# One block for projection, attention, state space part and retrieval, with pieces run between projection groups

## The chip, the cores and the metric

The kernel runs on all 8 cores of one Trainium2 chip. Each core computes one eighth of the tokens of both batches (128 of the 1,024 sample tokens, 32 of the 256 prompt tokens) and repeats what its tokens need of the others. The metric is the device time of the slowest core in microseconds (us), a median over runs.

## The reference, cut to what is computed

```python
def trunk(x, ...):
    hm = rms_norm(x, norm_mix_w)
    x = x + parallel_mixer(hm, w_in, rpb, conv_w, ..., w_out)
    hf = rms_norm(x, norm_ffn_w)
    x = x + peer_ffn(hf, w_query, sub_keys, expert_u, expert_v)
    return rms_norm(x, norm_final_w)

def parallel_mixer(h, ...):
    q, k, v, z, xbc, dt_raw = split(h @ w_in)
    att = neighbourhood_attention(q, k, v, rpb)       # 8 heads of 64, window 8 x 16
    ssd = ssd_bidirectional(xbc, z, dt_raw, ...)      # conv of 5 taps, silu, two scans, gate, norm
    return concat(att, ssd) @ w_out

def peer_ffn(h, ...):                                  # per token and head
    s = scores of query halves against 2 x 128 keys
    idx, gate = top 16 of the 16 x 16 pairs, softmax
    act = gelu(h . expert_u[idx]) * gate
    return sum(act * expert_v[idx])                    # 8 heads x 16 experts of 2 x 1024 f32
```

## The kernel before, in words

Four blocks follow one another, with a barrier of all engines and a clearing of semaphores between them; each has its own tiles and its own PSUM.

`project_in` computes the normalised input times `w_in` for 25 blocks of 128 output columns (`BLOCKS`): dt, four x, two B, two C, four each of z, q, k, v. Weights and input are split into a high and a low fp32r part, and each block takes three products (`PRODUCTS`) for each of 8 slices of the inner dimension (L271). x, B and dt cover 1,344 token columns (three matmuls of 448), k and v 884 (two of 442), C, z and q 256 (one). VectorE makes the low part of each weight block (`w_low`, L390), scales each result out of PSUM (L400), and runs the depthwise convolution, five passes over 1,344 columns for each x and B block (L417, L419); the first two blocks wait for nothing but their inputs, since the norm is applied to results (reciprocal of the norm in one instruction of 1,344 columns, L487). The logarithm and exponential of dt (`softplus`, L427 to L453) are some twenty small steps.

`attention` has ten units: eight heads of the sample and two units of four heads each of the prompt. A unit is `score` (L577, L578), bias and maximum, exponential, division, `turn` (L594, transposes of the probabilities), `weigh` (L606) and a copy into `mixT`. PE runs `score(n+2)`, `turn(n)`, `weigh(n-1)` in a loop.

`ssd` transposes nine chunks of x and B (L806), forms the decays, sums the states (`states`, L850) and, in a second block, the outputs (L966, L970), the gate and the norm. It starts the output projection with the state space half (L1032). SP issues `w_out` and ten of the 16 blocks of `w_query` there (L958).

`project_out_and_peer` finishes the output projection of the sample tokens, normalises (`x_norm`), transposes (L1153), computes the queries of one head (L1166), its scores (L1177) and the top 16 (`first_half`, `second_half`). Then POOL gathers expert rows, 128 rows of 8 KB to a gather (L1139), 160 gathers in all into a ring of eight slots: the first four lie in `pr_rows`, the others in the place of `w_out` and wait for the prompt's projection. For each gather VectorE takes a dot product (L1390), ScalarE makes a diagonal weight (L1282), and PE adds the weighted rows to `y` (L1194, `spread_pick`), which frees the slot. The prompt's output projection, 16 matmuls, stands on PE between the scores of the first unit and the first `spread_pick`; VectorE's `x_norm(1)` stands ahead of the first dot product. Queries and scores of later units are computed between the picks. The last gather is followed by a short chain: dot, weight, spread, last norm (L1416 to L1421), store.

## Time and profile before

| | |
|---|---|
| device time, median of 3 runs | 898.04 us (893.1 to 901.1) |
| span of the profiled execution, slowest core (core 4) | 894.6 us |
| spans of all cores | 874.8 to 894.6 us |
| PE, VectorE, ScalarE, POOL busy | 82%, 56%, 28%, 26% |
| moved by DMA | 207.79 MB, of which gathers 167.78 MB |
| largest shares of the chain that ended last | gathers 23%, PE 17%, issue 7% |

The page is of core 4. A stretch of the span is read by which engine is busy all through it; a busy share over the whole span hides that different engines fill different stretches. The granted TensorE clock is given as a share of 2.4 GHz.

### The profile page before, as it was taken

To read this page: it belongs to the slowest core of one execution; us is meant where nothing else is said; L and a number is where in the kernel's file an instruction comes from. 1 tells how busy PE (TensorE), PEld (TensorE's weight loads), DVE (VectorE), ACT (ScalarE), POOL (GpSimd) and SP (SyncE) were. 2 spreads that over 40 slices of the span, in tenths; PEclk is the share of its full clock that TensorE was granted. 3 is DMA by queue.
4 is the path that set the end of the run, shared out by engine and by line. 5 is a ranking of instruction groups with operands and counts; after the bars stand their busy time and mean duration, and the time that the engine had idled before them with its cause. 6 is when DMAs were issued, how large, how long until landed. Compare 5 with 4: busy or idle time off the path is not lost.

```text
span 894.6 us, 8499 instructions; the slowest of 8 cores (874.8 to 894.6 us)
## 1 busy us (share of the span) xinstructions
PE 736.7 (82%) x2713; PEld 459.5 (51%) x2713; DVE 498.4 (56%) x1355; ACT 251.0 (28%) x602; POOL 229.5 (26%) x183
## 2 busy tenths in 40 slices
PE   5899999999898997987877787868787877667676
PEld 4789999999755574554333333423143333223211
DVE  5889814665334344476464655556474755656454
ACT  6332221122233432232213222322223231222233
POOL 3400000000000400034333434334433335334440
PEclk9999989999958789989789998989888988888989
DMA  7511101223216007699999999999999999999994
GB/s 231 177 61 48 48 23 48 71 64 119 72 41 224 25 1 239 256 310 338 305 326 335 346 341 330 342 333 342 335 334 339 338 317 336 338 336 337 341 351 191
DMA packets 35516, 207.79 MB, mean 232 GB/s; under 512 B 5104, under 2 KB 5360, under 8 KB 14736
## 3 DMA queue, kind: packets, MB, share of 16 engines
q0 software_dynamic: 23040, 167.78, 55.0%
q1 hardware_dynamic: 12432, 39.48, 13.4%
q8 instruction: 21, 0.34, 0.2%
q14 instruction: 23, 0.19, 0.1%
HBM read 206.59 MB, written 0.66 MB: 232 GB/s over the span
## 4 chain that ended last, share of the span: by engine, by line
DMA 23%; PE 17%; issue 7%; POOL 5%; ACT 4%; DVE 4%; POOLq 0%; DVEq 0%
DMA pr_rows<-in_experts,pr_idx 12%; PE y_s L1194 12%; DMA w_out<-in_experts,pr_idx 11%; DVE pr_junk L1390 3%; POOL pr_rows L1139 3%; POOL w_out L1139 2%; ACT pr_a L1276 2%; PE y_p L1032 2%; PE y_p L1194 1%; PE y_s L1032 1%; ACT pr_diag L1282 1%; PE pr_q_ps L1166 1%; ACT pr_a L1273 1%; ACT L1273 0%; PE pr_s_ps L1177 0%
## 5 line engine op out<-in xcount | busy, mean ns | idle before, releaser
L1194 PE MATMUL y_s<-w_out,pr_diag 128*128 128x512 f32 x256 | 136.5, 694 | 56.3 <-ACT pr_diag L1282 56.3
L1194 PE MATMUL y_s<-pr_rows,pr_diag 128*128 128x512 f32 x256 | 136.0, 692 | 41.3 <-ACT pr_diag L1282 41.3
L1390 DVE SCALAR_TENSOR_TENSOR pr_junk<-w_out,hf 128x1024 f32<-128x1024 f32 x80 | 97.5, 1225 | 112.5 <-DMA w_out<-in_experts,pr_idx 112.5
L1139 POOL DMA_INDIRECT pr_rows<-in_experts,pr_idx x80 | 101.2, 1265 | 215.2 <-PE y_s L1194 83.1
L1390 DVE SCALAR_TENSOR_TENSOR pr_junk<-pr_rows,hf 128x1024 f32<-128x1024 f32 x80 | 97.0, 1225 | 82.2 <-DMA pr_rows<-in_experts,pr_idx 81.6
L1139 POOL DMA_INDIRECT w_out<-in_experts,pr_idx x80 | 97.3, 1216 | 150.6 <-PE y_s L1194 102.8
L1194 PEld LDWEIGHTS y_s<-w_out,pr_diag 128*128 128x128 f32 x256 | 55.8, 224 | 129.2 <-issue 67.5
L271 PE MATMUL pi_acc<-pi_h_hi,pi_w_hi 128*128 128x448 f32 (+2 forms) x376 | 105.3, 357 | 13.4 <-ACT pi_w_hi L344 9.9
L1194 PEld LDWEIGHTS y_s<-pr_rows,pr_diag 128*128 128x128 f32 x256 | 55.2, 221 | 117.8 <-issue 67.0
L271 PE MATMUL pi_acc<-pi_h_lo,pi_w_hi 128*128 128x448 f32 (+2 forms) x376 | 104.2, 354 | 0.1
L271 PE MATMUL pi_acc<-pi_h_hi,pi_w_lo 128*128 128x448 f32 (+2 forms) x376 | 103.5, 352 | 0.0
L271 PEld LDWEIGHTS pi_acc<-pi_h_hi,pi_w_hi 128*128 128x128 f32 x376 | 72.0, 193 | 19.1 <-ACT pi_w_hi L344 9.9
L271 PEld LDWEIGHTS pi_acc<-pi_h_lo,pi_w_hi 128*128 128x128 f32 x376 | 72.4, 193 | 5.2 <-issue 0.7
L271 PEld LDWEIGHTS pi_acc<-pi_h_hi,pi_w_lo 128*128 128x128 f32 x376 | 72.1, 192 | 5.0 <-DVE pi_w_lo L390 0.5
L344 ACT ACTIVATE pi_w_hi<-pi_wraw 128x1024 fp32r<-128x1024 f32 x25 | 26.5, 1059 | 116.9 <-PE pi_acc L271 116.9
L1273 ACT ACTIVATE pr_a<-pr_dots 128x4 f32<-128x4 f32 (+2 forms) x46 | 9.3, 203 | 167.0 <-DVEq L1393 166.9
L551 POOL COPY at_vpT<-vT 128x256 f32<-128x256 f32 x4 | 1.4, 394 | 205.4 <-POOLq L124 205.4
L1244 ACT ACTIVATE pr_qT<-pr_q_ps 128x160 f32<-128x160 f32 (+2 forms) x18 | 5.2, 287 | 137.9 <-PE pr_q_ps L1166 137.9
L1194 PE MATMUL y_p<-pr_rows,pr_diag 128*32 128x512 f32 x64 | 33.1, 677 | 11.4 <-ACT pr_diag L1282 11.4
L1282 ACT ACTIVATE pr_diag<-consts,pr_a 128x128 f32<-128x128 f32 x128 | 41.1, 390 | 1.1
L1194 PE MATMUL y_p<-w_out,pr_diag 128*32 128x512 f32 x64 | 32.0, 652 | 9.7 <-ACT pr_diag L1282 9.7
L419 DVE SCALAR_TENSOR_TENSOR xcT<-pi_xp,pi_taps,xcT 128x1344 f32<-128x1344 f32 x24 | 38.9, 1619 | 0.8
(252 smaller groups left out, 859.0 us busy)
## 6 DMA issues: line engine op xcount, KB each, us to landing
pi_wraw<-in_w_in SPq DMA_DIRECT2D x25, 512.0 KB, 3.4
xcT<-in_xT SPq DMA_DIRECT2D x8, 672.0 KB, 5.5
wq_late<-in_w_query SPq DMA_DIRECT2D x10, 512.0 KB, 16.9
w_out<-in_w_out SPq DMA_DIRECT2D x8, 512.0 KB, 7.3
bias<-in_bias_s SPq DMA_DIRECT2D x8, 288.0 KB, 2.9
wq<-in_w_query SPq DMA_DIRECT2D x4, 512.0 KB, 9.4
pr_rows<-in_experts,pr_idx POOLq DMA_INDIRECT x80, 10.2
w_out<-in_experts,pr_idx POOLq DMA_INDIRECT x80, 10.1
```

The source lines that it names most:

```text
L271: mm = pe.matmul(acc[:, acc_at(b), s * 512:s * 512 + tn], w[i][:, b % 2, k * P:(k + 1) * P], hT[j][:, k, t0:t0 + tn], start=(k + n == 0), ...
L344: act.activation(w[0][:, b % 2], wraw[:, b % WB], ACT.Copy).then_inc(w_hi, 1)
L419: ins = dve.scalar_tensor_tensor(out, xp[:, j:j + width], tap[j], out, ALU.mult, ALU.add)
L1032: mm = pe.matmul(y[:, h * 512:(h + 1) * 512], mixT[:, k, u * P:(u + 1) * P], w[:, k, h * 512:(h + 1) * 512], start=(k == 0), stop=(k == KD ...
L1139: pool.indirect_dma_start(out=rows(p), out_offset=None, in_=experts, in_offset=bass.IndirectOffsetOnAxis(ap=idx[:, n, j:j + 1], axis=0), b ...
L1166: mm = pe.matmul(q_ps[:, i % 2, 0:hi], wq_at(b)[:, k * P:(k + 1) * P], hT[:, k, 0:hi], start=(k == 0), stop=(k == KD - 1))
L1194: mm = pe.matmul(y[u][0:m, h * 512:(h + 1) * 512], diag[:, p % RING, 0:m], rows(p)[:, D + h * 512:D + (h + 1) * 512], start=(n == same[0] ...
L1244: act.activation(qT[:, b, lo:hi], q_ps[:, i % 2, lo:hi], ACT.Copy).then_inc(q_ready, 1)
L1273: own.link(act.activation(a[:, n, js[0]:js[-1] + 1], dots[:, n, js[0]:js[-1] + 1], ACT.Gelu))
L1276: own.add(act.activation(a[:, n, j:j + 1], a[:, n, j:j + 1], ACT.Copy, scale=gate[:, n, j:j + 1]))
L1282: act.activation(diag[:, p % RING, 0:m], eye, ACT.Copy, scale=a[:, n, j:j + 1]).then_inc(diag_ready, 1)
L1390: own.add(dve.scalar_tensor_tensor(junk[:, p % 2], rows(p)[:, 0:D], 1.0, hf[:, u], ALU.mult, ALU.mult, accum_out=dots[:, n, j:j + 1]))
```

## The change

There is one block with one set of semaphores; every tile has a hand-given address (`AT`). The projections are cut into 55 groups of one PSUM bank each (`GROUPS`), in another order: B, dt, x, C, z, then v, k, q four times. The first nine groups (B0, B1, dt) run by thirds of the columns while the input arrives, each third with its own norm. dt takes two products of three (`DT_PRODUCTS`). k and v take one group of 256 and two of 296 columns. After group g from 9 on, PE runs the pieces that hand-written tables put there: transposes, state sums, decays, outputs of the state space part, and score, turn and weigh of attention units 0 to 6 (of 6, weigh comes after the groups). Units 7 and 8 follow the last group, in turns with pieces of the sample's output projection. Attention unit 9 (a prompt unit), the prompt's output projection and its norm come after `peer_score(1)` on PE and after `gates(0)` on VectorE, where the first gathers may already run; seven slots of the ring are free from the start, and the eighth and all reused ones wait. Four blocks of `w_query` are loaded before, twelve after `x_norm(1)` (`hf_ready` 2). VectorE and ScalarE follow the same group numbers. State sums are formed for 128 columns at a time (72 matmuls of 128 columns in place of 36 of 256). Queries and scores between the picks come four picks later.

```diff
-BLOCKS = [("dt", 0), ("x", 0), ("v", 0), ("x", 1), ("v", 1), ("x", 2), ("v", 2), ("x", 3), ("v", 3), ("B", 0),
-          ("z", 0), ("k", 0), ("B", 1), ("z", 1), ("k", 1), ("C", 0), ("q", 0), ("k", 2), ("C", 1), ("q", 1),
-          ("z", 2), ("q", 2), ("k", 3), ("z", 3), ("q", 3)]
+DT_PRODUCTS = [(0, 0), (0, 1)]
+BLOCKS = [("B", 0), ("B", 1), ("dt", 0), ("x", 0), ("x", 1), ("x", 2), ("x", 3), ("C", 0), ("C", 1),
+          ("z", 0), ("z", 1), ("z", 2), ("z", 3), *((kind, i) for i in range(4) for kind in "vkq")]
...
+GROUPS = [(b, s) for s in range(3) for b in range(3)]
+GROUPS += [(b, s) for b in range(3, NB) for s in range(1 if BLOCKS[b][0] in "Czq" else 3)]
+NG = len(GROUPS)
+FIRST_G = [min(g for g, (x, _) in enumerate(GROUPS) if x == b) for b in range(NB)]
+LAST_G = [max(g for g, (x, _) in enumerate(GROUPS) if x == b) for b in range(NB)]
+BANKS = [4, 5, 2, 3, 0, 1, 4, 5, 2] + [(g + 1) % 2 for g in range(9, NG)]
+W_SLOT = {b: LAST_G[b - 3] + (4 <= b <= 8) for b in range(3, NB)}
+W_SLOT[4], W_SLOT[5] = 10, 11
...
+SCORE_AT = {34: 0, 37: 1, 41: 2, 44: 3, 46: 4, 49: 5, 52: 6}
+TURN_AT = {36: 0, 39: 1, 43: 2, 46: 3, 48: 4, 51: 5, 54: 6}
+WEIGH_AT = {38: 0, 42: 1, 45: 2, 47: 3, 50: 4, 53: 5}
...
+X_AT, X_REST_AT, STATES_AT = {15: 0, 18: 1, 21: 2, 25: 3}, {16: 0, 19: 1, 22: 2, 26: 3}, {17: 0, 20: 1, 23: 2, 27: 3}
...
+            for b in range(6, NB):
+                w_block(b)
+                if b == 18:
+                    sp.wait_ge(decayed, 3)
+                    for n in range(BIAS):
+                        bias_table(n)
+                if b == 20:
+                    sp.wait_ge(y_done, 2)
+                    for k in range(HALF_K, KD):
+                        sp.dma_start(wo[:, k], w_out[k]).then_inc(wo_in[k], 16)
+                if b == 21:
+                    bias_table(3)
+                if b == 22:
+                    bias_table(4)
+                    for k in range(HALF_K):
+                        sp.dma_start(wo[:, k], w_out[k]).then_inc(wo_in[k], 16)
+            sp.dma_start(xo[:], x_own).then_inc(rows_in, 16)
+            sp.wait_ge(t_taken, t_count(("yn", "p")))
+            sp.dma_start(wrow_ffn[:], rows_bcast(norm_ffn, D)).then_inc(rows_in, 16)
+            bias_table(5)
...
+            bias_table(6)
+            bias_table(7)
+            sp.wait_ge(summed, NG)
+            sp.wait_ge(taken, NG)
+            for b in range(2):
+                sp.dma_start(wq_at(b), w_query[b]).then_inc(wq_in[b], 16)
+            sp.dma_start(keys_T[:], keysT).then_inc(tables_in, 16)
+            bias_table(8)
+            bias_table(9)
+            for b in range(2, 4):
+                sp.dma_start(wq_at(b), w_query[b]).then_inc(wq_in[b], 16)
+            sp.wait_ge(h_turned, 4)
+            sp.wait_ge(hf_ready, 2)
+            for b in range(4, 2 * HEADS):
+                sp.dma_start(wq_at(b), w_query[b]).then_inc(wq_in[b], 16)
+            sp.wait_ge(p_scored, NU)
...
+            for p in range(PICKS):
+                n, j = divmod(p, TOPK)
+                if j % (TOPK // 2) == 0:
+                    pool.wait_ge(idx_ready, 2 * n + j // (TOPK // 2) + 1)
+                if p == RING - 1:
+                    pool.wait_ge(h_turned, 4)
+                    pool.wait_ge(hf_ready, 2)
+                if p >= RING:
...
+            for s_ in range(3):
+                startup(s_)
+            for g in range(9, NG):
+                project(g)
+                if g == 10:
                     dt_by_token()
+                if g == 11:
+                    turn_conv("B", 0, 0)
+                    turn_conv("B", 0, 1)
...
+                if g == 13:
+                    turn_conv("B", 1, 0)
+                    turn_conv("B", 1, 1)
...
+                if g in X_AT:
+                    turn_conv("x", X_AT[g], 0)
+                    turn_conv("x", X_AT[g], 1)
+                if g in X_REST_AT:
+                    turn_conv("x", X_REST_AT[g], 2)
+                if g in STATES_AT:
+                    states(STATES_AT[g])
+                if g in (23, 24, 25):
+                    decay_sums(g - 23)
+                if g == 25:
+                    own_products()
+                if g == 28:
+                    turn_z()
+                if g == 29:
+                    y_off(0)
+                    y_diag(0)
+                if g == 31:
+                    y_off(1)
+                    y_diag(1)
+                if g in V_AT:
+                    turn_v(V_AT[g])
...
+                if g in (39, 40):
+                    if g == 39:
+                        pe.wait_ge(y_taken, 2)
+                    project_out(0, g - 39, range(HALF_K, KD))
+                if g in WEIGH_AT:
+                    weigh(WEIGH_AT[g])
+                if g in TURN_AT:
+                    turn(TURN_AT[g])
+                if g in SCORE_AT:
+                    score(SCORE_AT[g])
+            weigh(6)
+            project_out(0, 0, [0])
+            project_out(0, 1, [0])
+            score(7)
+            project_out(0, 0, [1])
+            project_out(0, 1, [1])
+            score(8)
+            project_out(0, 0, [2])
+            project_out(0, 1, [2])
+            turn(7)
+            turn(8)
+            weigh(7)
+            weigh(8)
+            project_out(0, 0, [3], True)
+            project_out(0, 1, [3], True)
+            turn_h(0)
+            pe.wait_ge(tables_in, 16 * (CONSTS - 1))
+            query(0)
+            query(1)
+            peer_score(0)
+            query(2)
+            query(3)
+            peer_score(1)
+            score(9)
+            turn(9)
+            weigh(9)
+            pe.wait_ge(o_ready, NU - 1)
+            for half in range(2):
+                project_out(1, half, [4, 5, 6, 7, 0, 1, 2, 3], True)
+            turn_h(1)
+            for n in range(NU):
+                for j in range(TOPK):
+                    spread_pick(n * TOPK + j)
+                    if n + 2 < NU:
+                        if j in (7, 11):
+                            for i in query_half(n + 2, j // 4 - 1):
...
+            for s_ in range(3):
+                for k in range(KD):
+                    x_low(s_, k)
+                    if s_ == 0 and k < 2:
+                        w_low(k)
+                    if s_ == 0 and k == 4:
+                        w_low(2)
+                    if s_ and k == 4:
+                        variance(s_ - 1)
+                    if s_ and k == KD - 1:
+                        inverse(s_ - 1)
+                        dve.wait_ge(filled, 2)
+                        for g in range(3 * s_ - 3, 3 * s_):
+                            evict(g)
+            w_low(3)
+            variance(2)
+            dve.wait_ge(var, 3)
+            dve.memset(yb[:, 0], 0.0).then_inc(cleared, 1)
+            inverse(2)
+            evict(6)
+            evict(7)
+            dve.wait_ge(consts_in, 32)
+            convolve("B", 0)
+            evict(8)
+            for g in range(9, NG):
+                evict(g)
+                for b in range(4, NB):
+                    if W_SLOT[b] == g:
+                        w_low(b)
+                if g == 9:
+                    convolve("B", 1, (0, 1))
+                if g == 10:
+                    convolve("B", 1, (2, 3, 4))
+                if g == 11:
+                    softplus_in()
+                    convolve("x", 0, (0, 1))
+                if g == 12:
+                    softplus_out()
+                    convolve("x", 0, (2, 3, 4))
+                if g == 14:
+                    convolve("x", 1, (0, 1))
+                if g == 15:
+                    token_weights()
...
+            take(6)
+            bias_and_max(7)
+            norm_probs(7)
+            bias_and_max(8)
+            norm_probs(8)
+            take(7)
+            take(8)
+            dve.wait_ge(rows_in, 64)
             x_norm(0)
+            dve.wait_ge(tables_in, 16 * (CONSTS - 1))
             first_half(0)
             second_half(0)
             gates(0)
+            bias_and_max(9)
+            norm_probs(9)
+            take(9)
```

## Rows read from the trace of the kernel before

**Rows 1.** The page, 40 slices of the span: DMA share in tenths.
```profile
DMA  7511101223216007699999999999999999999994
```
**Rows 2.** Stretches of core 4: length; busy of each engine, count; clock; DMA share; GB/s.
```profile
0.00:240.00 240.00, 225.27 (x1183) 206.82 (x1183) 146.63 (x132) 65.53 (x60) 19.29 (x11) 0.98 0.27 87
240.00:294.00 54.00, 47.10 (x232) 30.88 (x232) 22.91 (x52) 19.04 (x46) 1.42 (x4) 0.68 0.36 121
...
338.00:366.00 28.00, 24.77 (x89) 13.75 (x90) 11.24 (x20) 4.30 (x12) 0.00 (x0) 0.88 0.91 302
```
**Rows 3.** Timeline of core 4, first and fifth gather; start us, length us, instruction.
```profile
378.80 1.23 POOL L1139 DMA_INDIRECT pr_rows<-in_experts,pr_idx  x1 [69.45 <-DVE pr_idx L1335]
...
387.48 1.00 POOL L1139 DMA_INDIRECT w_out<-in_experts,pr_idx  x1 [3.48 <-PE y_p L1032]
```
**Rows 4.** Timeline of core 4, VectorE: the last dot product.
```profile
882.49 1.23 DVE L1390 SCALAR_TENSOR_TENSOR pr_junk<-w_out,hf 128x1024 f32<-128x1024 f32 x1 [1.23 <-DMA w_out<-in_experts,pr_idx]
```
**Rows 5.** Longer stretches of core 4, columns as in rows 2.
```profile
360.00:372.00 12.00, 10.79 (x52) 6.86 (x50) 3.83 (x7) 2.69 (x7) 0.00 (x0) 0.91 1.01 405
...
520.00:640.00 120.00, 91.41 (x254) 39.67 (x254) 66.95 (x238) 33.59 (x110) 48.08 (x38) 0.89 1.00 337
```
**Rows 6.** Span and mean clock by core, one of the eight.
```profile
core 1: 884.5 us, clock 0.919
```
**Rows 7.** Timeline of core 1, POOL: its first gather.
```profile
363.72 1.23 POOL L1139 DMA_INDIRECT pr_rows<-in_experts,pr_idx  x1 [68.06 <-DVE pr_idx L1335]
```
**Rows 8.** Timeline of core 4, PE: projection matmuls of 448 and of 256 columns.
```profile
150.51 0.78 PE L271 MATMUL pi_acc<-pi_h_hi,pi_w_hi 128*128 128x448 f32 x3
151.13 0.78 PE L271 MATMUL pi_acc<-pi_h_lo,pi_w_hi 128*128 128x448 f32 x3
...
232.94 0.28 PE L271 MATMUL pi_acc<-pi_h_hi,pi_w_hi 128*128 128x256 f32 x1
233.06 0.28 PE L271 MATMUL pi_acc<-pi_h_lo,pi_w_hi 128*128 128x256 f32 x1
```
**Rows 9.** Timeline of core 4, PE: weigh at low clock; first and last of a unit at high.
```profile
262.96 2.59 PE L606 MATMUL at_oT<-at_probsT,at_v 128*64 128x128 f32 x10
...
277.30 1.13 PE L577 MATMUL at_scores<-kT,qT 64*128 64x512 f32 x2
...
279.22 1.45 PE L606 MATMUL at_oT<-at_probsT,at_v 128*64 128x128 f32 x10
```
**Rows 10.** Timeline of core 4, PE: six transposes, then four state matmuls (two records each).
```profile
317.81 0.82 PE L806 MATMUL s_t_ps<-consts,xcT 128*128 128x128 f32 x6
318.47 1.89 PE L850 MATMUL s_st<-s_xw,s_b 128*128 128x256 f32 x8
```
**Rows 11.** Groups by line and shape: the prompt's output projection.
```profile
L1032 PE MATMUL y_p<-w_out,mixT 128*128 128x512 f32 x32 | 13.9, 593 | 0.0
```
**Rows 12.** Timeline of core 4, VectorE: reciprocal of the norm, one convolution's taps.
```profile
55.65 8.55 DVE L487 RECIPROCAL pi_rstd<-pi_rstd 128x1344 f32<-128x1344 f32 x1 [1.60 <-ACT pi_rstd L369]
...
70.36 6.58 DVE L419 SCALAR_TENSOR_TENSOR xcT<-pi_xp,pi_taps,xcT 128x1344 f32<-128x1344 f32 x4
```
**Rows 13.** Timeline of core 4, VectorE: norms of both batches, gates, first dot product.
```profile
366.11 0.69 DVE L1399 TENSOR_TENSOR xo<-xo,y_s 128x512 f32<-128x512 f32 x1 [1.95 <-PE y_s L1032]
...
383.30 0.23 DVE L1382 TENSOR_SCALAR pr_gate<-pr_ex,pr_den 128x16 f32<-128x16 f32 x1
...
386.72 0.69 DVE L1399 TENSOR_TENSOR xo<-xo,y_p 128x512 f32<-128x512 f32 x1 [1.87 <-PE y_p L1032]
...
392.56 1.23 DVE L1390 SCALAR_TENSOR_TENSOR pr_junk<-pr_rows,hf 128x1024 f32<-128x1024 f32 x1
```
**Rows 14.** DMA issues: count, size, median us to landing.
```profile
wq_late<-in_w_query SPq DMA_DIRECT2D x10, 512.0 KB, 16.9
```
**Rows 15.** A stretch of core 4, columns as in rows 2.
```profile
248.00:276.00 28.00, 27.31 (x84) 17.22 (x83) 10.86 (x21) 7.97 (x21) 0.00 (x0) 0.50 0.13 37
```
**Rows 16.** Timeline of core 4, PE: the wait ahead of that stretch.
```profile
245.80 0.87 PE L627 MATMUL at_turned<-consts,vT 128*64 128x128 f32 x4 [2.00 <-ACT at_v L699]
```

More of the change, by code:

```diff
@@ new lines, in y_off @@
+            def y_off(q):
+                at, n = own_columns(KINDS[q])
+                pe.wait_ge(st_taken, 4)
+                pe.wait_ge(decayed, 3)
+                if q:
+                    pe.wait_ge(off_taken, 1)
+                for d in range(2):
+                    for g in range(2):
+                        mm = pe.matmul(off_ps[0:n, d, g * 256:(g + 1) * 256], cT[:, g, at:at + n],
+                                       state[:, q, d, g * 256:(g + 1) * 256], start=True, stop=True)
+                mm.then_inc(off_done, 1)
@@ new lines, in project_out @@
+            def project_out(q, half, ks, done=False):
+                for k in ks:
+                    pe.wait_ge(wo_in[k], 16)
+                    if k >= HALF_K:
+                        pe.wait_ge(t_taken, t_count(("yn", KINDS[q])))
+                    elif q == 0:
+                        pe.wait_ge(o_ready, unit_of_head(2 * k + 1) + 1)
+                    else:
+                        pe.wait_ge(o_ready, UNITS.index(("p", k // 2)) + 1)
+                    first, last = (HALF_K, HALF_K - 1)
+                    mm = pe.matmul(y[q][:, half * 512:(half + 1) * 512], mixT[q][:, k],
+                                   wo[:, k, half * 512:(half + 1) * 512], start=(k == first), stop=(k == last))
+                if done:
+                    mm.then_inc(projected, 1)
@@ new lines, in spread_pick @@
+            def spread_pick(p):
+                n, j = divmod(p, TOPK)
+                kind, i = UNITS[n]
+                u_, m_ = (0, CH_S) if kind == "s" else (1, CH_P)
+                same = [x for x in range(NU) if UNITS[x][0] == kind]
+                pe.wait_ge(diag_ready, p + 1)
+                if p == 0:
+                    pe.wait_ge(x_added, 4)
+                for h in range(2):
+                    mm = pe.matmul(y[u_][0:m_, h * 512:(h + 1) * 512], diag[:, p % RING, 0:m_],
+                                   rows(p)[:, D + h * 512:D + (h + 1) * 512],
+                                   start=(n == same[0] and j == 0), stop=(n == same[-1] and j == TOPK - 1))
+                mm.then_inc(spread, 1)
@@ new lines, in _ @@
+            act.wait_ge(tables_in, 16 * (CONSTS - 1))
+            turned_out(0)
+            x_norm(0)
+            queries_out([0, 1])
+            scores_out(0)
+            queries_out([2, 3])
+            scores_out(1)
+            exps(0)
+            exp(9)
+            probs_out(9)
+            turned_out(1)
+            x_norm(1)
+            for n in range(NU):
+                for g in range(len(PARTS[n])):
+                    weights(n, g)
+                    done = whole(n, g)
+                    if n == NU - 1 and done == 1:
+                        last_norm(0)
+                    if n == NU - 1 and g == len(PARTS[n]) - 1:
+                        act.activation(neg[0:CH_P], ssq_ffn[0:CH_P, 1:2], ACT.Sqrt)
+                    if done == 2 and n + 1 < NU:
+                        exps(n + 1)
+                    if n + 2 < NU:
+                        if done in (1, 2):
+                            queries_out(query_half(n + 2, done - 1))
+                        if done == 3:
+                            scores_out(n + 2)
@@ L384, in _ @@
+            last_norm(1)
         @block.vector
```

2009 lines of the change are left out of this document (994 added, 1015 removed).

## The prediction

> **What bounds the kernel now.** I read the page's slices first. Up to slice 17 the DMA share is mostly below three tenths, then it stands at nine or more to the end [rows 1]. So the span has two parts with different limits. The table by stretches shows the first: PE is busy 225 of the first 240 us, 47 of the next 54, and 25 of the 28 ahead of 366 [rows 2]. PE bounds the projections, and after them the attention and the state space part as well; the barriers between the blocks are small beside it. The second part begins with the first gather, issued at 378.8 us [rows 3], and its last dot product starts at 882.5 us [rows 4]. In between the DMA engines are busy without a break at about 337 GB/s [rows 5]; PE at 76% and VectorE at 56% of that stretch follow. A gather moves 128 rows of 8 KB, 1.05 MB, so 3.11 us at that rate; 160 of them take 498 us of the 503.7 us between the two rows. From there 12.1 us remain to the end of the span of 894.6.
>
> The sum to change is therefore: first gather F, plus the DMA work behind it, plus 12.1 us. The profiled span of 894.6 us lies 3.4 us below the median of the runs, 898.0, and I add that 3.4 at the end.
>
> The list of cores warns of one thing: core 4 took 894.6 us, core 1 884.5 [rows 6], and core 1 issued its first gather at 363.7 us, 15 us earlier [rows 7]. The difference is the clock: on core 4 PE waited 2.0 us for ScalarE [rows 16] and then had half the clock (1.2 GHz) for 28 us although it was busy 27 of them, and had 2.4 GHz again by 277 [rows 9, 15]. Matmul work there took nearly twice as long, 2.59 against 1.45 us for one `weigh` [rows 9]. The metric is the slowest core, so such an episode is in it.
>
> **The change part by part: the front.** All of this is PE work, and putting pieces between projection groups takes nothing of it away: one PE runs both. What can be gained is matmuls that go, waits of PE, and the half clock.
>
> Projections. Three matmuls of 448 columns start 0.62 us apart, one of 256 0.115 us after the last [rows 8]: 0.207 and 0.115 us, 0.45 ns a column; 296 columns should take 0.134. A group is 24 matmuls: 4.96 us (448), 2.78 (256), 3.2 (296). From group 9: twelve of x, 59.5 us; ten of C, z, q, 27.8; eight blocks of v and k at 9.2, 73.4. Together 160.7 us.
>
> Start. Nine groups ahead of that: six of 24 matmuls and three of 16 (dt) are 192 by 0.207, 39.7 us, and three sums of squares 2.3. PE began at 10 us before; now the first product needs a low weight part too (1.2 us), but a smaller piece of the input. I take 11 us, so group 9 begins at 53 us.
>
> Pieces, at full clock. A transpose is 0.82 us by 6; 62 of x and B take 8.5, 28 of v 3.8 [rows 10]. A state matmul of 256 columns is 1.89 by 4; of 128 columns I take what a matmul of `weigh` of that width takes, 1.45 by 5, less overlap 0.27, so 72 are 19.6 us against 15.7 before [rows 9, 10]. dt transposes and sums 5.2, decays 4.1, products, z, outputs and their transposes 8.7, by the same rates. Eight attention units at 3.3 us (277.30 to 280.67, less overlap) and one prompt unit, by its columns, of 2.1: 28.5 [rows 9]. The sample's output projection, as the prompt's, 13.9 [rows 11]. Sum 92.3 us.
>
> Waits. VectorE must do, after the norm of the third part (0.4 of a reciprocal of 8.55: 2.9 us), two evictions and the whole first convolution (6.58 and 0.92 us) before it evicts the dt group [rows 12]. From 53 us that is about 67.5; PE, after groups 9 and 10 at 63, stands before `dt_by_token` until then: 4.5 us. The softplus chain (7.5 us of small steps) comes after two more half convolutions and holds `dt_sums` for 3; `states(2)` waits for a half convolution in front of `x_tokens`, 3.5. Behind the last group units 7 and 8 hang on a chain score, bias, exp, norm, turn, weigh with only six output matmuls to fill it: about 8. Together 19 us. Zero such waits is the lower bound, 40 us the upper (each of the 46 groups losing half a microsecond at a semaphore besides).
>
> Sum: 53 + 160.7 + 92.3 + 19 = 325 us for the end of the sample's projection. From there to the first gather it was 12.7 us (366.1 to 378.8) [rows 3, 13]; the two halves now end close together, so 13. F would be 338. For clock episodes and small issue gaps I add 12 (core 4 lost 15 [rows 6, 7]; fp32r groups between the pieces should make episodes shorter): F = 350 us, bounds 330 to 372. Before: 378.8. Gain 29 us on the slowest core, only some 14 against core 1.
>
> **The change: behind the first gather.** Two things are moved here, and both are paid.
>
> First, the dot products start later. Before, gates of unit 0 were done 4.7 us after the first gather and the first dot started 13.8 after it [rows 3, 13]. Now VectorE, after the same gates, takes bias and maximum of unit 9 (0.9), waits for its exponential with a table load (2.0), divides (0.5), PE turns and weighs (2.5 with ScalarE's copy), and only then, in PE's order, come 16 matmuls of 13.9 us [rows 11], then the norm chain of 5.9 us (386.7 to 392.6 before) [rows 13]. That is 4.7 + 5.9 + 13.9 + 5.9, 30 us, and PE has stood idle for some 7 us, so 2 us for a low clock: first dot at F + 32. Seven gathers are free to run under it, 22 us. The DMA queues then run empty from about F + 24 to F + 33.5, when the loads issued behind the norm set in. Before, only four were free, and the fifth was issued 8.7 us after the first [rows 3], while four take 12.4: no gap. This costs 9.5 us.
>
> Second, twelve blocks of `w_query`, 6.3 MB [rows 14], and 0.5 MB of the last norm's weights move from a stretch in which DMA had room to one in which it has none. At the 337 to 405 GB/s of the two stretches [rows 5] that is 17 to 20 us; I take 19. It is nothing only if the gathers leave room, and their DMA share of 1.00 [rows 5] says no. The Trainium skill ("DMA: Bandwidth & Descriptors", Issuing engines are not separate DMA queues) says that transfers of all issuing engines run on the same 16 DMA engines and interleave. By that rule the bytes add, and the sum stays; were SP's loads free, it would be 19 us less.
>
> Sum: restart at F + 33.5; 153 gathers by 3.11, 476 us; 19; and 4 of the 6 us by which the old stretch exceeded its bytes: last landing at F + 532.5, against F + 503.7. Cost 29 us. Later query positions (four picks, 12 us of gathers) are hidden: scores are needed a whole group of four gathers later.
>
> Total: 350 + 532.5 + 12.1 = 894.6, plus 3.4: **898 us**. Gain and cost cancel.
>
> **The rivals.** (A) The forecast, front 29 shorter, back 29 longer: 898, and 889 to 907 us with the small terms off by a few us each. Chance 0.42.
>
> (B) Faster. PE finds each piece ready, waits shrink from 19 to 6, and dense work keeps the clock high on all cores: F = 326 to 330, and the total 874 to 878. For it: PE was busy 225 of 240 us wherever projections ran, at clock 0.98 [rows 2]. Against: VectorE's convolutions of 7.5 us stand in front of evictions that PE needs within 5. It decides if F is below 341. Chance 0.28.
>
> (C) Slower, by the clock. One wait of 2.0 us cost core 4 half the clock for 28 us [rows 15, 16]. The new stream has waits of 3 to 8 us at four places; half-clock stretches of 26 to 50 us beyond those in my 12 us add half their length: F = 363 to 375, total 911 to 923. Against: fp32r groups between the pieces. It decides from 18 us of such stretches more than I allowed. Chance 0.18.
>
> (D) Slower, by the order behind the gathers: the prompt's 16 matmuls run wholly at half clock (27.8 us) behind PE's idle stretch, the dots start at F + 45, and the DMA gap is 22 us: 911. Chance 0.07.
>
> (E) The interleaving gives nothing: PE waits as much between groups as it did at the barriers, F = 375, total 923. Chance 0.05.
>
> **How the numbers follow.** About 1% (9 us) is what a measurement of this kernel can tell from no change. Faster by more than that is B, 0.28; slower C, D and E, 0.30; within it A, 0.42. The bounds of F (330 to 372) with a back of 520 to 545 and its ends span 866 to 933; cut to 874 (the lower end of B) and 920 (inside C and E) they leave about 0.2 outside. A's own range is 889 to 907.
>
> **What would show it.** Right: first gather near 350 us on the slowest core, 335 to 345 on others; a PE wait of some 4.5 us near 63 us before the dt transposes; PE nearly all busy up to 310; a DMA gap of 7 to 11 us about 24 us after the first gather; then 1.00 to the end with last dot 526 to 538 after the first gather; cores closer together than 20 us. Wrong: a first gather before 335 or after 365; no gap and a back part that is not longer (then loads were hidden); DMA share under 0.95 between 450 and 850, which would mean that PE or VectorE, not DMA, sets the pace.

## The result, and the profile after

| | before | after |
|---|---|---|
| device time, median of 4 runs | 899.57 us (893.1 to 953.03) | 925.6 us (923.81 to 926.44) |
| ratio to before | | 1.031 (95% interval 1.0256 to 1.0363) |
| span of the profiled execution, core 4 | 894.6 us | 921.8 us |
| first gather F, by core | 359.6 to 378.8 | 351.1 to 359.8 |
| F to last dot, core 4 | 503.7 us | 550.2 us |
| F to last dot, median of the cores | 506.6 us | 547.1 us |

Medians here and below are over all runs, disturbed ones too, which the intervals leave out.

The change makes the kernel 3% slower; the forecast was 898 us, with a range of 874 to 920. F is the start of a core's first gather. The time up to F is called the front, the time from F to the start of the last dot product the back. Core 4 is the slowest of both profiles: its front is 19.4 us shorter, its back 46.5 us longer. The page of the changed kernel, DMA share in tenths, answers to [rows 1]; the core lines to [rows 6]:

```profile
DMA  9422002233531052799999997999999999999994
```
```profile
core 1: 919.9 us, clock 0.894
...
core 4: 921.8 us, clock 0.884
```

The timeline of core 4, POOL and then VectorE, answers to [rows 3, 4, 13]:

```profile
359.43 1.20 POOL L528 DMA_INDIRECT rows_a<-in_experts,idx  x1 [175.55 <-DVE idx L1486]
...
367.53 1.01 POOL L528 DMA_INDIRECT rows_a<-in_experts,idx  x1 [0.30 <-issue]
391.48 1.29 POOL L528 DMA_INDIRECT rows_b<-in_experts,idx  x1 [22.94 <-DVE hf L1561]
397.64 1.00 POOL L528 DMA_INDIRECT rows_a<-in_experts,idx  x1 [4.88 <-PE yb L869]
```
```profile
390.66 1.23 DVE L1541 SCALAR_TENSOR_TENSOR junk<-rows_a,hf 128x1024 f32<-128x1024 f32 x1
...
909.62 1.23 DVE L1541 SCALAR_TENSOR_TENSOR junk<-rows_b,hf 128x1024 f32<-128x1024 f32 x1 [1.22 <-DMA rows_b<-in_experts,idx]
```

Seven gathers are issued from 359.4 us on, then POOL stands for 22.9 us until the prompt's norm is done; the first dot product starts at F + 31.2. The stretches of core 4 (columns as in [rows 2]) show what DMA does then, and later, at 550 to 570 us, where PE computes the queries of the prompt unit (unit 4):

```profile
370.00:380.00 10.00, 10.00 (x21) 4.24 (x20) 1.38 (x2) 0.00 (x0) 0.00 (x0) 0.83 0.99 318
380.00:390.00 10.00, 5.64 (x20) 2.50 (x18) 1.82 (x5) 3.41 (x7) 0.00 (x0) 0.85 0.51 204
390.00:400.00 10.00, 6.99 (x12) 3.07 (x13) 9.25 (x44) 4.12 (x12) 2.71 (x3) 0.64 0.66 202
...
550.00:560.00 10.00, 6.87 (x26) 4.18 (x26) 3.97 (x7) 4.02 (x12) 0.60 (x2) 0.71 0.78 316
560.00:570.00 10.00, 7.99 (x30) 3.41 (x30) 4.39 (x33) 2.70 (x10) 4.85 (x4) 0.84 0.69 226
...
520.00:640.00 120.00, 90.02 (x258) 42.12 (x259) 67.55 (x269) 28.35 (x99) 42.16 (x35) 0.83 0.94 314
```

From 380 to 400 us DMA moves some 200 GB/s in place of 318. From 520 to 640 us its share is 0.94, where before it was 1.00 [rows 5]. The timelines of four engines of core 4 show what went on in the dip at 550 us:

```profile
546.24 1.23 DVE L1541 SCALAR_TENSOR_TENSOR junk<-rows_b,hf 128x1024 f32<-128x1024 f32 x1 [1.17 <-DMA rows_b<-in_experts,idx]
```
```profile
548.52 3.65 PE L837 MATMUL sc<-hT,wq 128*128 128x32 f32 x32
```
```profile
550.43 0.20 ACT L1107 ACTIVATE qyP<-sc 128x32 f32<-128x32 f32 x1 [8.04 <-PE sc L837]
...
554.85 1.28 ACT L1145 ACTIVATE diag<-consts,a 128x128 f32<-128x128 f32 x4
```
```profile
559.88 1.95 POOL L528 DMA_INDIRECT rows_a<-in_experts,idx  x1 [9.39 <-PE yb L869]
```

VectorE has the last dot product of a group of four at 547.4. ScalarE has to copy the results of PE's queries first, in the order of its program, waits 8.0 us for them, and makes the diagonal weights only at 554.9; PE's spreads start at 555.3, and POOL has stood for 9.4 us when they free a slot. The whole back of core 4 as one stretch, first of the kernel before, then of the changed one:

```profile
378.80:882.49 503.69, 383.95 (x976) 171.56 (x975) 290.53 (x1078) 135.77 (x438) 198.49 (x160) 0.88 0.98 334
```
```profile
359.43:909.62 550.19, 399.40 (x1003) 176.62 (x1004) 291.87 (x1084) 137.31 (x453) 196.69 (x160) 0.84 0.96 318
```

Length times rate is 168 MB before and 175 MB after. Length times the share that is not busy is about 10 and 22 us of idle time; stretches of 10 us give it more finely, 10.7 and 24.5. The busy time is then 493.0 and 525.7 us, at 341 and 333 GB/s. So of the 46.5 us, 20 are 6.9 MB more, 13 a lower rate and 14 idle time. It is not shown that the lower rate comes from the change. Before, core 4 and its neighbour had the best rate of the eight (the others 335 to 338 GB/s), and the changed kernel has 333 to 336 on all cores; but in later profiles, on two chips, b_later has 336 to 344 and the changed kernel 336 to 342.

The waits of PE on core 4 from 40 to 370 us (us in total, times, longest):

```profile
PE sc L783 <- DVE probs L1453: 7.4, 1, 7.4
PE yb L601 <- DVE adt_btw L1363: 5.1, 1, 5.1
PE yb L642 <- DVEq L1390: 4.4, 1, 4.4
PE yb L595 <- DVE dtT L1304: 3.8, 1, 3.8
PE tr L783 <- DVE probs L1453: 1.7, 1, 1.7
```

The first is unit 9 behind the gathers (`turn(9)`); the next are `dt_sums`, `states(2)` and `dt_by_token`, and the last belongs to units 7 and 8. Ahead of these, PE waited until 13.2 us for its first product.

### The profile page after: what moved, and what is told of

It reads as the page before. It is cut to its first block, busy times and chain, and to the rows that moved or that the text cites. A ratio compares the mean times of both kernels' runs of the same rounds, so it can differ in the third digit from the quotient of the medians.

```text
span 921.8 us, 9182 instructions; the slowest of 8 cores (908.6 to 921.8 us)
## 1 busy us (share of the span) xinstructions
PE 724.6 (79%) x2971; PEld 460.5 (50%) x2971; DVE 501.5 (54%) x1417; ACT 263.1 (29%) x679; POOL 240.4 (26%) x195
## 4 chain that ended last, share of the span: by engine, by line
PE 49%; DMA 25%; DVE 9%; issue 7%; ACT 5%; POOL 4%; SPq 0%; POOLq 0%; DVEq 0%; ACTq 0%
DMA rows_b<-in_experts,idx 23%; PE acc L548 17%; PE yb L869 13%; POOL rows_a L528 4%; PE sc L837 3%; PE acc L869 2%; PE tr L548 2%; DVE junk L1541 2%; PE yb L642 2%; PE acc L722 2%; ACT a L1139 2%; DVE xcb L1320 1%; PE sc L548 1%; DMA bias<-in_bias_s 1%; ACT diag L1145 1%
## 5 line engine op out<-in xcount | busy, mean ns | idle before, releaser
L869 PE MATMUL yb<-rows_a,diag 128*128 128x512 f32 x448 | 257.4, 738 | 120.0 <-ACT diag L1145 120.0
L528 POOL DMA_INDIRECT rows_a<-in_experts,idx x140 | 174.3, 1245 | 485.8 <-PE yb L869 227.9
L1541 DVE SCALAR_TENSOR_TENSOR junk<-rows_a,hf 128x1024 f32<-128x1024 f32 x140 | 170.4, 1227 | 175.7 <-DMA rows_a<-in_experts,idx 175.2
L869 PEld LDWEIGHTS yb<-rows_a,diag 128*128 128x128 f32 x448 | 103.2, 237 | 261.8 <-ACT diag L1145 134.1
L548 PE MATMUL acc<-hA_hi,w_hi 128*128 128x256 f32 (+2 forms) x352 | 113.4, 322 | 0.0
L548 PE MATMUL acc<-hA_lo,w_hi 128*128 128x256 f32 (+2 forms) x352 | 108.9, 309 | 0.0
L548 PE MATMUL acc<-hA_hi,w_lo 128*128 128x256 f32 (+2 forms) x344 | 105.9, 308 | 0.0
L548 PEld LDWEIGHTS acc<-hA_hi,w_hi 128*128 128x128 f32 x352 | 66.7, 189 | 3.8 <-issue 2.2
L548 PEld LDWEIGHTS acc<-hA_lo,w_hi 128*128 128x128 f32 x352 | 66.8, 190 | 2.0 <-issue 0.9
L548 PEld LDWEIGHTS acc<-hA_hi,w_lo 128*128 128x128 f32 x344 | 65.1, 189 | 1.1
L1541 DVE SCALAR_TENSOR_TENSOR junk<-rows_b,hf 128x1024 f32<-128x1024 f32 x20 | 24.5, 1226 | 38.2 <-DMA rows_b<-in_experts,idx 38.1
L528 POOL DMA_INDIRECT rows_b<-in_experts,idx x20 | 22.4, 1119 | 32.4 <-DVE hf L1561 22.9
```

The source lines that it names most:

```text
L528: pool.indirect_dma_start(out=rows(p), out_offset=None, in_=experts, in_offset=bass.IndirectOffsetOnAxis(ap=idx[:, n, j:j + 1], axis=0), b ...
L548: mm = pe.matmul(bank_of(g)[:, 0:n], w[wi][:, b % WR, k * P:(k + 1) * P], moving(g, hj, k), start=(k + i == 0), stop=(k == KD - 1 and i == ...
L869: mm = pe.matmul(y[u_][0:m_, h * 512:(h + 1) * 512], diag[:, p % RING, 0:m_], rows(p)[:, D + h * 512:D + (h + 1) * 512], start=(n == same[ ...
L1541: own.add(dve.scalar_tensor_tensor(junk[:, p % 2], rows(p)[:, 0:D], 1.0, hf[:, u_], ALU.mult, ALU.mult, accum_out=dots[:, n, j:j + 1]))
```

## Experiments

Each kernel ran on one chip beside the kernel before, but not all on the same chip: b_later, b_later_loads, a_early and a_noload ran on one, a_same, a_front, a_gap and a_combo on a second, the others below the two first profiles on a third. "Back" is the median of the eight cores of a profile. It compares better between chips than the time, since the front varies with the granted clock (below), and the back hardly does: in b_later_loads the two cores at 0.77 and 0.79 from 110 to 160 us have 524.1 and 527.9 us, the others 521.8 to 527.0. Two profiles of the changed kernel gave 547.1 and 544.3 us, so a difference under 3 us says little.

| kernel | time, median | before beside it | back | DMA idle in it |
|---|---|---|---|---|
| before (first profile) | | | 506.6 | 6 to 11 |
| changed (first profile) | | | 547.1 | 19 to 29 |
| b_later | 909.1 | 895.3 | 505.7 | 9 to 14 |
| b_later_loads | 912.0 | 895.3 | 525.5 | 9 to 14 |
| changed, again (a_same) | 932.6 | 895.2 | 544.3 | 23 to 31 |
| a_early | 929.0 | 895.3 | 536.4 | 17 to 25 |
| a_noload | 923.9 | 895.3 | 530.9 | 32 to 41 |
| a_front | 924.5 | 895.2 | 545.7 | 18 to 31 |
| a_gap | 927.1 | 895.2 | 535.1 | 12 to 25 |
| a_spread | 932.4 | 892.1 | 542.9 | 17 to 26 |
| a_combo | 903.8 | 895.2 | 525.6 | 11 to 17 |
| a_combo2 | 904.0 | 892.1 | 524.0 | 8 to 13 |

**One part alone, in the kernel before: late positions, then late loads.**

```diff
-                        if j in (3, 7):
+                        if j in (7, 11):
-                        if j == 11:
+                        if j == 15:
```

> The kernel before with one part of the change alone: the queries of a later unit are computed after picks 7 and 11 of a unit (before: 3 and 7), their scores after pick 15 (before: 11), on PE and on ScalarE. Computes the same. Forecast's step (later positions are hidden): device time within 3 us of before, first gather to last dot product still 504 to 509 us. Rival (positions cost: in the changed kernel VectorE waits for scores and the DMA share dips at 550 to 570 us): 4 to 10 us slower, idle time of the DMA engines between the first gather and the last dot product 15 to 25 us in place of 7 to 14.

ScalarE's copies move with them. Back 505.7 against 506.6 us: hidden, as forecast. The times scatter too much to say it (896.9 to 957.7 us, beside 891.7 to 932.8). The second kernel adds this:

```diff
-                loads += [(wq_late[:, b], w_query[WQ + b], wq_in[WQ + b]) for b in range(WQ_LATE)]
...
+            sp.wait_ge(hf_ready, 2)
+            for b in range(WQ, 2 * HEADS):
```

> As b_later, and besides blocks 4 to 15 of w_query are loaded only behind the norm of both batches, as in the changed kernel (before: ten of them during the state space part, two at the start of the last block). 6.3 MB more move behind the first gathers. Bytes theory: 17 to 20 us slower than b_later, DMA busy time between first gather and last dot 18 to 20 us more, bytes there 175 to 176 MB in place of 169. Rival (loads hidden in what the gathers leave): within 3 us of b_later. Second rival (the blocks come late and PE waits for them ahead of the spreads, so the ring stands): over 24 us slower than b_later, the excess as DMA idle time in the first 60 us behind the first gather.

Back 525.5, 19.8 us more than b_later. The whole back of core 2, of b_later and then of b_later_loads:

```profile
363.60:869.40 505.80, 373.31 (x976) 166.88 (x975) 290.97 (x1078) 135.39 (x438) 196.54 (x160) 0.90 0.98 332
```
```profile
364.70:889.50 524.80, 377.62 (x976) 169.36 (x975) 290.69 (x1078) 135.58 (x438) 192.06 (x160) 0.88 0.98 332
```

The same share and rate over 19 us more, that is 168 and 174 MB: idle time did not grow. So the loads cost their bytes, within a microsecond of the forecast's 19; the ratio to the kernel before is 1.018 (1.010 to 1.025). The Trainium skill ("DMA: Bandwidth & Descriptors", Issuing engines are not separate DMA queues) says that SP's and POOL's transfers share the 16 DMA engines; these 19.8 us agree.

**The changed kernel with its positions back.**

```diff
-                        if j in (7, 11):
+                        e = 4 if n else 0
+                        if j + e in (7, 11):
```

> The changed kernel with one part undone: from unit 1 on, queries after picks 3 and 7 and scores after pick 11, as before the change (unit 0 keeps 7, 11 and 15, since its blocks of w_query are just being loaded). Computes the same. Positions cost: 5 to 10 us faster than the changed kernel (915 to 921 us), no dip of the DMA share at 550 to 570 us. Positions hidden: within 3 us of the changed kernel, and the dip stays, so that the four queries of the prompt unit themselves or something else makes it.

Back 536.4 against 544.3 in the changed kernel run again (a_same). Core 2 of a_early, then of a_same:

```profile
369.20:906.40 537.20, 391.26 (x1003) 173.05 (x1004) 291.81 (x1084) 137.28 (x453) 199.33 (x160) 0.87 0.97 326
```
```profile
369.40:914.00 544.60, 399.81 (x1004) 176.78 (x1005) 291.88 (x1083) 137.69 (x453) 186.11 (x160) 0.85 0.96 321
```

The same bytes, and some 7 us less of idle time by the cores' medians. The time, 929.0 us where 915 to 921 was expected, does not show this: all eight first gathers stand at 364 to 372 us there. Positions that cost nothing in the kernel before cost 8 us here.

The dip at 550 to 570 us was expected to go, and only half of it did. Core 2 of a_early:

```profile
550.00:560.00 10.00, 6.57 (x31) 2.91 (x30) 4.10 (x8) 4.09 (x11) 4.94 (x4) 0.99 0.76 245
```

By the mean of the cores the idle time from F + 180 to 210 is 5.5 us in a_same; in a_early 3.0 us are left, from F + 170 to 210. The rest of the gain lies in smaller dips later.

**Without the twelve loads.** The queries use blocks 0 to 3 of `w_query` in place of 4 to 15, so the output is another; as many gathers move as many bytes.

```diff
-            for b in range(4, 2 * HEADS):
-                sp.dma_start(wq_at(b), w_query[b]).then_inc(wq_in[b], 16)
+                b = b % 4
```

> The changed kernel without the twelve late loads: queries use blocks 0 to 3 of w_query in place of 4 to 15, so that the output is another and the picked rows too; as many gathers of as many bytes. Bytes theory: 19 to 21 us faster than the changed kernel (904 to 907 us), DMA busy time behind the first gather down by 19 us, idle time unchanged. Rival (loads were hidden): within 3 us of the changed kernel. Second rival (late blocks held up queries and ring as well): 25 to 35 us faster, DMA idle time down by 6 us or more as well.

Back 530.9, only 13.4 us less than a_same, where I had expected 19 to 21. The time, 923.9 us, is 9 below a_same where 904 to 907 was expected; its first gathers stand at 364 to 373 us. Busy time fell by 21 us, but idle time rose by 10. A stretch of core 4 (its F is 366) shows where:

```profile
386.00:416.00 30.00, 18.03 (x41) 7.67 (x40) 20.18 (x90) 9.86 (x27) 6.43 (x5) 0.85 0.54 191
```

Fourteen of 30 us are empty. In the first 60 us behind F the idle time is 18 to 20 us here, 10 to 12 in the changed kernel. The late loads are issued with the first dot (from 390.7 us on core 4 of the changed kernel), when only the eighth slot is free, and fill the last 8 us of a hole that is really some 17 us long (19 to 20 less the 2 to 3 us in which the first gathers start up). So the loads taken out alone give back less than they cost, since part of the hole they filled stands open.

**The changed kernel beside its parts.**

> The changed kernel itself, beside its variants on one chip. The two variants of it so far (a_early, a_noload) had a granted clock of 0.80 on all eight cores from 110 to 160 us, where the first profile of the changed kernel had 1.00, and first gathers at 364 to 373 us in place of 351 to 360. If that comes from the chip or the hour, this run shows it too on such a chip, and first gather to last dot is still 541 to 550 us. If it came from the edits, this run has 1.00 and first gathers at 351 to 360 us.

The edits are not the cause: six of eight cores of the unedited kernel have the low clock (below), and F is 366.6 to 373.3 on them, 352.3 and 357.7 on the other two. Back 544.3.

**The waits for dt and states.** Besides this, `STATES_AT` has 24 in place of 23.

```diff
                     turn_conv("B", 1, 1)
-                    dt_sums()
                 if g == 14:
                     turn_conv("B", 1, 2)
+                    dt_sums()
```

> The changed kernel with two pieces of PE one group later: the dt sums behind group 14 in place of 13 (PE waited 5.1 us for VectorE's softplus there) and states(2) behind group 24 in place of 23 (4.4 us). Computes the same. Theory that these two waits and the low clock behind them are what the front lacks: first gather 9 to 14 us earlier than in the changed kernel, the time too. Rival (VectorE is what paces this stretch, the wait moves to the next group): under 3 us, and waits of the same length stand at the projection groups.

The waits of PE on core 4 from 40 to 370 us:

```profile
PE sc L783 <- DVE probs L1453: 7.4, 1, 7.4
PE yb L595 <- DVE dtT L1304: 3.8, 1, 3.8
PE acc L548 <- DVE xp L1304: 2.5, 2, 1.7
```

Both waits are gone, and 2.5 us stand at projection groups instead. Cores with full clock have F at 340.9 to 347.1 us, where the first profile of the changed kernel had 351.1 to 359.8: 10 us by medians. The two waits were 9.5 us, and 2.5 are new; that the rest is a low clock behind the waits is not shown. Back 545.7, unchanged. Ratio 1.028 (1.020 to 1.036).

**The gap.**

```diff
             score(9)
+            for half in range(2):
+                project_out(1, half, [4, 5, 6, 7, 0, 1])
             turn(9)
             weigh(9)
-                project_out(1, half, [4, 5, 6, 7, 0, 1, 2, 3], True)
+                project_out(1, half, [2, 3], True)
```

> The changed kernel with 12 of the 16 matmuls of the prompt's output projection (those that do not need unit 9) between score(9) and turn(9) on PE, where PE waited for VectorE. Computes the same. Forecast's step (dots late, seven free slots, DMA empty for 8 to 10 us): first dot at first gather + 20 to 23 us in place of 31, the gap gone, first gather to last dot 8 to 10 us shorter. Rival (the ring refills whatever was lost, since DMA is not the limit behind it): under 3 us.

```profile
391.00:401.00 10.00, 8.10 (x14) 3.56 (x15) 9.25 (x46) 3.17 (x11) 3.29 (x3) 0.69 0.93 278
```

This is core 0, whose F is 369.1: 0.93 where the changed kernel had 0.51 and 0.66. The first dot is at F + 21.4 on every core, the idle time of DMA in the first 60 us is 2 to 3.5 us in place of 10 to 12, and the back is 535.1: 9.2 us less. Ratio 1.035 (1.031 to 1.039), with a low clock on all eight cores of its profile.

**Together.** a_combo is a_early, a_gap, a_front, and this:

```diff
+            sp.wait_ge(o_ready, NU - 1)
+            for b in (6, 7):
+                sp.dma_start(wq_at(b), w_query[b]).then_inc(wq_in[b], 16)
```

> a_front, a_gap and a_early together, and blocks 6 and 7 of w_query loaded once units 7 and 8 are done, ahead of the first gathers (their places are free by then). Computes the same. If the costs are separate: 10 (front) + 9 (gap) + 9 (positions, as first gather to last dot in a_early) + 3 (1 MB less behind the first gather), 28 to 33 us faster than the changed kernel, so 892 to 898 us, level with the kernel before. Rival (they hide one another: the gap lets the ring run down, where the other parts find slack): 15 to 22 us faster.

903.8 us, 28.8 below the changed kernel on that chip, inside the 28 to 33 expected, but above 892 to 898, since the changed kernel itself took longer there. Back 525.6: 9.2, 8 and 3.3 us (1.1 MB by the busy rate) off 544.3 give 523.8. So the costs add, and in the profile the cores at full clock have F at 338.5 to 346.9.

**The prompt's narrow queries divided.**

```diff
-        UNIT_QUERIES = [[0, 1], [2, 3], [4, 5], [6, 7], [8, 9, 10, 11],
+        UNIT_QUERIES = [[0, 1], [2, 3], [4, 5, 6], [7, 8, 9], [10, 11],
```

> The changed kernel with one thing else: the four narrow queries (32 prompt columns, blocks 0 to 3) that all stand in front of the prompt unit 4 are divided, one to unit 2, one to unit 3, two to unit 4. Query positions stay late. Computes the same. Theory that these four queries between two picks make the dip at 540 to 570 us (PE takes 3.65 us twice for them and its spreads come late): that dip goes, first gather to last dot 3 to 6 us shorter than the 544 of the changed kernel. Rival (late positions alone make the dips): the dip at unit 4 stays and the length is within 2 us.

Back 542.9, 1.4 less. Core 3 of a_same, then two stretches of core 3 of a_spread:

```profile
560.00:570.00 10.00, 6.87 (x15) 3.29 (x15) 4.85 (x7) 3.83 (x11) 1.00 (x1) 0.66 0.73 287
```
```profile
510.00:520.00 10.00, 8.74 (x15) 3.89 (x16) 3.70 (x6) 2.05 (x8) 2.09 (x3) 0.69 0.65 233
...
550.00:560.00 10.00, 6.96 (x29) 3.98 (x27) 4.10 (x8) 2.93 (x10) 4.01 (x4) 1.00 0.99 351
```

The dip leaves 550 us and stands at 510: 3.0 us from F + 140 to 160 by the mean of the cores, and 0.9 left from F + 190 to 200. So the four queries of unit 4 alone do not make the loss.

> a_combo with the narrow queries divided as in a_spread, and VectorE's eviction of the dt group ahead of the first convolution. Computes the same. First gather to last dot 519 to 523 us (a_combo 525.5): the 498 us of gathers, 16 for 5.3 MB of w_query, the rest small dips. First gathers 337 to 347 us on cores with a granted clock of 1.00 from 110 to 160 us, 355 to 361 on those with 0.81, as in a_combo. Time 897 to 902 us, so still not under before; 888 if all cores keep 1.00.

Back 524.0; 904.0 us, ratio 1.017 (1.009 to 1.025), both just above what was expected. a_combo still has 4.6 us of idle time from F + 150 to 190 by the mean of the cores, a_combo2 0.9. So with the positions back, the queries in front of unit 4 do make a dip; the back as a whole is only 1.6 us shorter, within the scatter. No version beats the kernel before.

**The low clock.** In most of these profiles cores in pairs have a granted clock of 0.81 over some 150 us, from about 23 or 75 us on (cores 4 and 5 of a_late twice, 300 us in all). Core 4 of a_combo, a stretch (columns as in [rows 2]) and its timeline, then the same of core 0:

```profile
110.00:160.00 50.00, 50.00 (x291) 48.39 (x290) 34.72 (x43) 8.16 (x8) 7.81 (x4) 0.81 0.12 43
```
```profile
127.05 0.40 PE L551 MATMUL acc<-hA_hi,w_hi 128*128 128x448 f32 x1
127.28 0.40 PE L551 MATMUL acc<-hA_lo,w_hi 128*128 128x448 f32 x1
...
361.94 1.20 POOL L531 DMA_INDIRECT rows_a<-in_experts,idx  x1 [181.83 <-DVE idx L1492]
```
```profile
110.00:160.00 50.00, 49.18 (x326) 45.82 (x325) 39.90 (x50) 11.40 (x11) 7.81 (x4) 1.00 0.14 48
```
```profile
125.59 0.36 PE L551 MATMUL acc<-hA_hi,w_hi 128*128 128x448 f32 x1
125.79 0.36 PE L551 MATMUL acc<-hA_lo,w_hi 128*128 128x448 f32 x1
...
346.90 1.20 POOL L531 DMA_INDIRECT rows_a<-in_experts,idx  x1 [173.70 <-DVE idx L1492]
```

Matmuls start 0.23 us apart in place of 0.20, with PE busy throughout, and F is 15 us later. From 240 us on core 4 has 0.99 and more, and PE stays as busy:

```profile
240.00:250.00 10.00, 10.00 (x70) 8.98 (x69) 2.98 (x7) 1.97 (x6) 0.00 (x0) 0.99 0.68 189
```

Four variants of a_combo2 were to find the cause. In a_pause PE waits before the second third (`x_lo` 14).

> a_combo2 with one wait more: PE begins the second third of the columns only when VectorE has made six of its eight slices, a pause of some 4 us at 29 us, where the kernel before had one of 2.9 us. Computes the same. Theory that the stretch of 0.81 (some 150 us long, cores in pairs) follows on PE's unbroken work from 15 to 66 us beside three busy engines: it becomes as rare as in the kernel before, mean clocks of 0.90 to 0.92 on all cores, time 890 to 895 us. Rival (the pause does nothing for it): the same share of cores at 0.81, and the time 3 to 4 us over a_combo2.

906.8 us, ratio 1.020 (1.010 to 1.029), and four of eight cores low, against two in a_combo2: the pause costs some 3 us and shows no gain in the clock. The next three stand beside a_combo2 itself; a_late holds the second third's input until `x_lo` 4, a_nopool cuts six of POOL's seven additions in each third to one column, so its norm leaves out most of the sum; a_both is the two together.

> a_combo2 once more, as the control of the next three on their chip. If the 0.81 stretch belongs to the program, half or more of the core pairs show it again (mean clock of the core 0.86 to 0.885 in place of 0.89 to 0.92), first gathers at 354 to 362 us on them and 338 to 348 on the others, time 900 to 905 us. If it belongs to the chip, all cores may be free of it, the time then 887 to 892 us.

904.5 us, ratio 1.015 (1.010 to 1.020); four cores low; back 526.2.

> a_combo2 with the input of the second third of columns loaded only once VectorE has made four slices of the first third (at about 19 us), so that the DMA share from 15 to 25 us falls to some 0.6, as in the kernel before. Computes the same. If DMA traffic beside four busy engines draws the lower clock: stretches of 0.81 that begin at 23 us vanish, and the time is 5 to 12 us below c2_again. Rival (traffic has no part in it): as many cores at 0.81 as in c2_again, time within 3 us of it.

905.4 us; six of eight cores low, though the DMA share from 15 to 25 us is 0.41 to 0.66 on the eight cores, where c2_again has 0.96 and more.

> a_combo2 where POOL adds only the first column of six of the seven sums of squares of each third, so that the norm is wrong and POOL is nearly idle in the first 60 us. If the load of the four engines together draws the lower clock: no 0.81 stretch that begins at 23 us, and the time 5 to 12 us below c2_again. Rival: as many cores at 0.81 as in c2_again.

901.9 us, ratio 1.013 (1.009 to 1.017); four cores low.

> a_late and a_nopool together. If the load of the start as a whole is the cause, this one shows the fewest cores at 0.81; if stretches that begin at 75 us stay as frequent, the start does not decide them, and the time stays within 3 us of c2_again.

902.1 us, ratio 1.005 (0.994 to 1.015); two cores low. In each of the last three profiles one pair still has 0.81 from about 25 us on. Nothing here shows a clear effect, so the cause stays open. What it costs can be read: one run each of a_late and of a_both had a mean clock of 0.898 or more on all cores and took 887.6 and 888.1 us, where their other runs took 901 to 918. That is just under the 891.4 of the kernel before beside them, though a_both leaves work out.

## Why the prediction was wrong, point by point

- **First gather** (350; bounds 330 to 372): 359.4 us on core 4, inside the bounds, 9.4 us late. **Start**, 53 us for group 9, was 56.9: PE's first product came at 13.2 us in place of 11, and the matmuls up to 18.3 us started 0.37 us apart, not 0.207. **Waits**: 4.5 before `dt_by_token` was 3.8; `dt_sums` 3 was 5.1; `states(2)` 3.5 was 4.4; all waits together, 19, were 22 from 57 to 347 us. So the start and the waits make 7 of the 9.4 us. a_front, which removes two of the waits, brings F forward by 10. The 13 us from the sample's projection to F held (346.8 to 359.4).
- **The gain against core 1.** The warning that it would be about 14 us against core 1 was still too high: 363.7 to 359.1 is 4.6.
- **Gap** (9.5 us): right, in place and size. First dot at F + 31.2 (forecast 32), share 0.51 from 380 to 390, and 9.2 us back when it was filled.
- **Loads** (19 us): right by b_later_loads, 19.8. What I did not say is that in the changed kernel they fill 8 us of a longer hole; taken out alone they give back 13.4.
- **"Later query positions are hidden": the step that failed outright.** It holds in the kernel before (b_later) and fails in the changed one: 8 us (a_early), as idle DMA time at 550 to 570 us and in smaller dips after. There POOL waited 9.4 us for spreads that free its slots, and not for indices, and the spreads waited for weights that ScalarE makes behind its copies of the queries. The forecast asked only when the scores are needed, which is another wait. I argued from "a whole group of four gathers later" and did not lay it beside the late start and the four narrow queries of unit 4. Which of the differences between the kernels makes positions cost is not settled: a_spread excludes that it is the four queries alone, and a_combo against a_combo2 shows that they have a part in the dip.
- **The sum of the back** (29): 19.8 + 9.2 + 8 = 37, of 38.6 between b_later and a_same. The forecast's 29 is the first two. On core 4 the back was 46.5 us longer, 550.2 against my bound of 545. The sum took 337 GB/s for every byte, and this core had 332.6 while busy: 7 us over 175 MB, the second term that was off. Why its rate was lower is open.
- **Ends** (12.1 and 3.4): 12.2 and 3.8.
- So the front was 9.4 and the back 17.7 us too low: 27 of the 27.6 us. Of the back, 8 are the positions, 7 the rate, and some 3 are not accounted for. **Rivals B and E** fell by F, 359.4, between their 330 and 375. **Rival C** (slower, by the clock) named the right side with the wrong cause: it wanted F at 363 to 375, which came only in later profiles, on cores at 0.81 over some 150 us. **Rival D** (dots at F + 45) fell: they came at F + 31.2. My range reached 920, since I gave both signs their chance on the front and hardly any to the back.

## What to carry to other kernels

Where a stretch is bound by DMA from end to end, every byte and every microsecond of an empty ring moved into it costs its full time, unless two of them fall on the same hole, as the late loads and the late dots did here. What is gained ahead of it is only what the slowest core gains. Ask of each thing moved behind the first gather whether PE, which stood idle just before, could have done it there: a_gap moved 12 matmuls ahead of a wait and gave 9 us. And weigh small shifts of order by the slack of the new kernel, not of the old one.

## What was not expected of the hardware

A third granted clock. Beside 1.00 and the half clock, cores run at 0.81 while PE is busy without a break. By the clock from 110 to 160 us these are two of 24 core profiles of the kernel before and its two variants (0.77 and 0.79, which include some half clock), none of eight in the first profile of the changed kernel, 66 of 104 in those after it, on three chips. On the 0.81 cores F is 14 to 17 us later by medians in a_combo2, a_same and a_combo, 10 to 18 in all profiles of the changed kernel and its variants that have both kinds; the changed kernel took 932.6 us with six such cores in its profile, 925.6 without. The Trainium skill ("TensorE: Matmul & The Clock Gate", Seeing it yourself) tells of a peak-current limiter that grants 13/16 (0.81) to a whole die once three of its cores run dense matmuls. The level agrees with 0.81 here. The extent does not: in a_combo cores 2 and 3 had 0.81 while 0 and 1 of the same die kept 1.00, and the kernel before, with PE busy for 50 of 50 us on all eight cores from 110 to 160 us, kept 0.93 to 1.00. The measured rows decide, and what sets it off stays open.
